# Two padded SBUF tiles cut to their used width in a single-core transformer layer

**Trace summary.** How to read it: one execution, slowest core, us unless ns; L and a number is a source line. 1 busy time by engine, 2 the same in 40 slices (tenths; PEclk the granted TensorE clock), 3 DMA queues, 4 the chain that set the end, 5 groups by cost and what they waited for, 6 DMA issues and landing times.

```text
span 1360.9 us, 18027 instructions
## 1 busy us (share of the span) xinstructions
PE 1324.1 (97%) x6648; PEld 1112.9 (82%) x6648; DVE 710.0 (52%) x880; ACT 542.0 (40%) x964; POOL 332.8 (24%) x229
## 2 busy tenths in 40 slices
PE   6999999999999978999999999999999999999998
PEld 6888888888888866788888888888888888888886
DVE  7699989898999997435113131313222222222227
ACT  5667767677777774333221112121212111111122
POOL 2111011101101000552441423232323232322331
PEclk9999999999999998999999999999999999999999
DMA  5000000000000004320020202011111111111112
GB/s 216 17 31 32 17 31 33 15 31 31 16 31 31 16 1 141 108 75 19 32 78 16 78 16 77 31 62 46 49 43 62 46 46 46 46 47 47 48 47 108
DMA packets 18340, 66.72 MB, mean 49 GB/s; under 512 B 2032, under 2 KB 2032, under 8 KB 18288
## 3 DMA queue, kind: packets, MB, share of 16 engines
q1 hardware_dynamic: 16704, 60.30, 12.5%
q10 hardware_dynamic: 1584, 5.77, 1.3%
HBM read 61.87 MB, written 4.19 MB: 49 GB/s over the span
## 4 chain that ended last, share of the span: by engine, by line
PE 94%; DVE 3%; ACT 1%; DMA 0%; issue 0%; POOL 0%; SPq 0%; DVEq 0%; POOLq 0%; ACTq 0%
PE bank L1284 12%; PE bank L1282 12%; PE bank L1286 12%; PE bank L1124 6%; PE bank L1125 6%; PE bank L1126 6%; PE bank L1350 5%; PE bank L1349 5%; PE bank L1351 5%; PE bank L1224 4%; PE bank L1198 3%; PE bank L1200 3%; PE bank L1244 2%; PE bank L1243 2%; PE bank L1172 2%; PE bank L1174 2%
## 5 line engine op out<-in xcount | busy, mean ns | idle before, releaser
L739 POOL TENSOR_TENSOR w_lo<-raw,w_hi 128x1024 fp32r<-128x1024 f32 x86 | 210.6, 2454 | 823.8 <-ACT w_hi L459 823.5
L1284 PE MATMUL bank<-hnT_lo,w_hi 128*128 128x512 f32 (+1 forms) x712 | 277.0, 389 | 0.0
L1282 PE MATMUL bank<-hnT_hi,w_hi 128*128 128x512 f32 (+1 forms) x712 | 276.8, 389 | 0.0
L1286 PE MATMUL bank<-hnT_hi,w_lo 128*128 128x512 f32 (+1 forms) x712 | 275.0, 386 | 0.0
L1029 DVE TENSOR_TENSOR sg<-bank,sg 128x512 f32<-128x512 f32 x44 | 30.4, 692 | 430.4 <-ACT sg L670 430.4
L459 ACT ACTIVATE w_hi<-raw 128x1024 fp32r<-128x1024 f32 x88 | 92.2, 1059 | 397.0 <-PE bank L1286 347.2
L934 DVE TENSOR_TENSOR_SCAN stay<-stay,diag_one 128x256 f32<-128x256 f32 (+7 forms) x128 | 180.3, 1409 | 3.7 <-ACT stay L573 3.7
L1282 PEld LDWEIGHTS bank<-hnT_hi,w_hi 128*128 128x128 f32 x712 | 133.8, 188 | 28.7
L1286 PEld LDWEIGHTS bank<-hnT_hi,w_lo 128*128 128x128 f32 x712 | 133.8, 188 | 28.2
L1284 PEld LDWEIGHTS bank<-hnT_lo,w_hi 128*128 128x128 f32 x712 | 134.0, 188 | 26.6
L1043 DVE TENSOR_TENSOR y<-bank,y 128x512 f32<-128x512 f32 x160 | 108.4, 690 | 85.1 <-PE bank L1351 77.3
(11 more groups left out here) (117 smaller groups left out, 2114.4 us busy)
## 6 DMA issues: line engine op xcount, KB each, us to landing
raw<-in_units SPq DMA_DIRECT2D x98, 512.0 KB, 3.2
acc<-in_x SPq DMA_DIRECT2D x8, 512.0 KB, 9.6
x_in<-in_x ACTq DMA_DIRECT2D x8, 512.0 KB, 3.3
out<-y SPq DMA_DIRECT2D x7, 512.0 KB, 2.6
g_pre_s<-in_mix_pre SPq DMA_DIRECT2D x1, 512.0 KB, 5.2
g_post_t<-in_mix_post ACTq DMA_DIRECT2D x1, 512.0 KB, 4.4
g_ffn_t<-in_ffn_pre ACTq DMA_DIRECT2D x1, 512.0 KB, 4.4
g_out<-in_ffn_post ACTq DMA_DIRECT2D x1, 512.0 KB, 3.7
```

What stands on the lines that cost most here:

```text
L739: nc.gpsimd.tensor_tensor(w_lo[slot], raw[:, raw_slot, :], w_hi[slot].bitcast(F32), ALU.subtract).then_inc(w_ready, 1)
L1282: nc.tensor.matmul(dst, wh, hnT_hi[:, kt, cols], start=(kt == 0 and b == 0), stop=False, skip_group_check=halves > 1)
L1284: nc.tensor.matmul(dst, wh, hnT_lo[:, kt, cols], start=False, stop=False, skip_group_check=halves > 1)
L1286: mm = nc.tensor.matmul(dst, wl, hnT_hi[:, kt, cols], start=False, stop=last, skip_group_check=halves > 1)
```

**Old kernel.**

- time, median of 3: 1363.26 us (1362.75 to 1363.61)
- the profiled execution: time, span: 1362.75 us, 1360.9 us
- PE matmul busy: 1324.1 us (97%), 6648 instructions
- PE weight loads busy: 1112.9 us (82%)
- DVE busy: 710.0 us (52%)
- ACT busy: 542.0 us (40%)
- POOL busy: 332.8 us (24%)
- granted TensorE clock, mean: 0.994

**Reference program.**

```python
def stick_breaking_mixer(h, w_qkv, w_o):
    # A[t,s] = sigmoid(z_ts) * prod_{s<j<t} (1 - sigmoid(z_tj)), z = q.k/sqrt(d)
    q, k, v = jnp.split(h @ w_qkv, 3, axis=-1)
    ...
    log_stay = jnp.where(before, jax.nn.log_sigmoid(-z), 0.0)
    log_pass = lax.cumsum(log_stay, axis=3, reverse=True) - log_stay
    a = jnp.where(before, jnp.exp(jax.nn.log_sigmoid(z) + log_pass), 0.0)
    ...
    return o @ w_o

def swiglu_ffn(h, w_gu, w_down):
    g, u = jnp.split(h @ w_gu, 2, axis=-1)
    return (jax.nn.silu(g) * u) @ w_down

# layer
hn = rmsnorm(x, ln_mix_pre[i])
x = x + rmsnorm(stick_breaking_mixer(hn, ...), ln_mix_post[i])
hn = rmsnorm(x, ln_ffn_pre[i])
x = x + rmsnorm(swiglu_ffn(hn, ...), ln_ffn_post[i])
```

**Modification.**

`mhalf`, a constant of which one column is read, is allocated with 1 column instead of 16 (4 bytes instead of 64 in each partition), and the pad behind `stay` is 4 columns instead of 16 (16 bytes instead of 64). `mhalf[:, :]` is now what `mhalf[:, 0:1]` was. The fill of `mhalf` and the zeroing of `stay` write the smaller tiles, once each. No instruction is added or taken away.

By the rounding to 32 bytes every tile behind `mhalf` starts 32 bytes earlier. `mhalf` starts at a multiple of 64 bytes, so `A`, `q_*`, `k_*`, `vT`, `V`, `stay`, all tiles of `tr`, `st` and `two` go from a multiple of 64 to 32 bytes past one. `stay` takes 9280 bytes before and 9248 after rounding, so `AT_hi` and `AT_lo` start 64 bytes earlier and stay at multiples of 64. Nothing ahead of `mhalf` moves: `hnT_*`, `acc`, `raw`, `w_hi01`, `w_lo01`, `ident`, `diag_one`.

```diff
-        mhalf = alloc(ctx, "mhalf", [P, 16])
+        mhalf = alloc(ctx, "mhalf", [P, 1])
...
-                stay = alloc(qk, "stay", [P, GROUP_W + 16])
+                stay = alloc(qk, "stay", [P, GROUP_W + 4])
...
-                nc.gpsimd.tensor_tensor(rstd[:, col:col + 1], ms[:, col:col + 1], mhalf[:, 0:1],
+                nc.gpsimd.tensor_tensor(rstd[:, col:col + 1], ms[:, col:col + 1], mhalf[:, :],
                                         ALU.pow).then_inc(rstd_done, 1)
...
-                nc.gpsimd.tensor_tensor(rstd[:, t:t + 1], ms[:, t:t + 1], mhalf[:, 0:1],
+                nc.gpsimd.tensor_tensor(rstd[:, t:t + 1], ms[:, t:t + 1], mhalf[:, :],
                                         ALU.pow).then_inc(rstd_done, 1)
```

**Estimate beforehand.** The prediction took TensorE to bound the kernel almost everywhere; with nothing removed that counts and moved starts costing TensorE nothing, the sum was 0, so it expected 1364 us, between 1361 and 1371.

**Outcome.** The kernel now needs 0.69% more time.

The kernel got slower: 1372.68 us, median of 4 (1372.12 to 1373.91), against 1363.25 us before; the ratio is 1.0069, with a 95% interval of 1.0057 to 1.0081. That is 9.4 us. The profiled execution took 1373.54 us with a span of 1370.8 us, 9.9 us more than before. The experiments further down ran beside the kernel before once more, which took 1362.97 us next to the first four and 1363.19 us next to the last two; these are medians of its fast executions, and single slow ones (such as 1656 us, with a granted clock of 0.753) are left out.

A forecast was written before the change was run, and what follows sets the result against it.

The forecast's parts named there:

- TensorE bounds the kernel, and VectorE has slack: Attention and feed-forward: TensorE busy for all 200.00 and 600.00 us; VectorE has about 18 us, or 9%, slack in attention.
- A start off a multiple of 64 bytes costs ScalarE 2 ns, and VectorE has room for more: Sigmoids into A and stay: 600 against 602 ns; VectorE could take 9% more per instruction before TensorE waits.
- The sum is 0 if TensorE's reads cost nothing more: Whole kernel: moved tiles add 0 us if TensorE's own reads of them cost no more; no change, chance 0.52.
- the term put at nothing: TensorE's own reads of the moved tiles, taken to cost nothing more, 0 us.
- The likeliest case: Whole kernel: no change in time, expected 1364 us, chance 0.52.
- two ScalarE rows: Sigmoid into A, at multiples of 64 bytes, 600 ns; into stay, 4 bytes later, 602 ns, same 512 columns.
- The way to a slower time: Matmuls reading moved tiles: 3.6 ns lost on each, together 7 us, ending at 1370 us; slower had chance 0.36.
- its estimate of about 900: Matmuls on q, o and the third ring buffer, counted at about 900 among those losing 3.6 ns.
- its 7 us: Total loss over 576 transposes, 512 products with V and about 900 more matmuls, at 3.6 ns each.
- half a line lost: Each matmul reading a moved tile loses 8 columns at 0.45 ns, or 3.6 ns.

The follow-up runs named there:

- first four: Kernel after: y and h back, 1367.35 us; third ring buffer, g_out, sg back, 1367.89 us. Kernel before: hnT 32 bytes later, 1381.04 us; mhalf 32 columns, 1357.36 us.
- last two: Kernel before with every tile 128 bytes later, 1362.88 us, and kernel before with every tile 32 bytes later, 1363.49 us.

**Why the prediction was wrong.**

The main cause of the 9.4 us: TensorE reads two operands, the stationary one that is loaded as weights and the moving one that streams past it. The change put the stationary operands of nearly two thirds of the feed-forward products, the third of the three weight buffers (w_hi2, w_lo2) and h (h_hi, h_lo), 32 bytes instead of 64 away from the moving operands (by their starts within 128 bytes), and the next product follows each such product 4.4 ns later (233.3 ns from start to start instead of 228.9). With y and h alone put back the kernel took 1367.35 us, with the third weight buffer alone (and its two neighbours g_out and sg) put back 1367.89 us; 5.0 and 4.5 us came back of 9.4. With every tile shifted by 32 bytes, so that the distances stayed and no large tile started at a multiple of 64, the kernel took 1363.49 us, the time before.

- **TensorE bounds the kernel, and VectorE has slack.** Right. TensorE is busy for all 600.00 us of the stretch from 700 to 1300 us before and after, and its waits didn't grow (5.6 us before and 5.2 after for the low part of the transposed attention weights, AT_lo). That is why a few nanoseconds on a matmul come out at the end in full.
- **A start off a multiple of 64 bytes costs ScalarE 2 ns, and VectorE has room for more.** The outcome was right: ScalarE's sigmoids took 600 ns each after the change, into A (600 before) and into stay (602 before), and VectorE's product of A and stay kept its mean (858 and 857 ns). The 2 ns were not the price of a start, as they went away with both tiles off the multiple.
- **The sum is 0 if TensorE's reads cost nothing more.** This is the step that failed: the term put at nothing measured 4.4 ns on each of about 1870 products of the feed-forward part, 8.2 of the 9.4 us. The likeliest case let two ScalarE rows stand for the engine that sets the end, and no row of TensorE was asked. The trace before held the answer. Gate and up products with the same instructions on the same shapes had 226.7 ns with two of the weight buffers and 228.9 ns with the third, and the third was the one that started 64 bytes off; the two kinds follow each other in every step of the loop. The place of a tile was already costing time in the kernel before, so to move it could not be taken as free. The windows view over single blocks would have shown the same step for the down products, whose h started 64 bytes off too: 89 matmuls in 20 us, against 90 of gate and up with the first two weight buffers.
- **The way to a slower time.** A loss on each matmul that reads a moved tile, 3.6 ns by some 2000 products, ended at 1370 us, 2.7 us short of the measured time. Its kind was right. Its list of products was not: the 576 transposes and the products with V, which it counted, kept their pace (from start to start 87.5 and 87.3 ns for the transposes; 1600 matmuls of the attention took 272.25 us before and 272.05 after). The 1056 down products, whose stationary operand h moved, were not on it by name, and its estimate of about 900 for q, o and the third weight buffer was low, as that buffer alone has 1008. So its 7 us came near the 9.4 in part by luck. The size was 4.4 ns and not 3.6. Its reason, half a line lost because a start is off a multiple of 64, fell as well, with the whole layout shifted by 32 bytes at no cost. It had a chance of 0.36, and with the 226.7 and 228.9 ns of the trace before it would have been the likeliest case; the range ended at 1371, 1.7 us too low.

The Trainium skill, "TensorE: Matmul & The Clock Gate", section "Step-by-step: what each phase is for", says that TensorE has two independent read ports into SBUF and that loading the next tile's weights takes no read bandwidth from the running matmul. If the two reads didn't touch each other in any way, the distance of their starts shouldn't matter. Here it does: the distance between matmuls was 226.7 ns with the starts equal within 128 bytes, 228.9 at 64 apart and 233.3 at 32 apart. That read bandwidth is what the two share isn't shown. The Trainium skill, "SBUF — State Buffer", section "Operand start alignment", asks that an operand start at a multiple of its element size, 4 bytes for fp32. The starts at 32 and 96 past a multiple of 128 agree with that, and with everything shifted by 32 bytes the kernel was no slower (1363.49 us against 1363.19).

What stays open. Why the distance of the starts counts was not shown; that the two reads of TensorE meet somewhere is only an argument. With hnT alone shifted by 32 bytes (1381.04 us), the down products, which don't read hnT and whose operands kept their distance, took 233.3 ns; the same addresses with hnT shifted by 128 gave 228.9. So the distance of its own starts doesn't settle the pace of a product. It isn't simply the pace of the block ahead either: with y and h alone put back the down products ran at 229.1 ns right behind blocks at 233.4. In the attention neither the narrower products after the change nor, with hnT shifted by 32, the projections of the same shape as gate and up (235.4 ns against 234.5) slowed as the feed-forward products did, and no run shows why.

**What to carry to other kernels.**

Where TensorE is the bound and long runs of 512-column products reload their weights for every matmul, try the same start within 128 bytes for the stationary and the moving tiles: in this kernel 64 bytes of pad more in front of the tiles was worth 5.6 us (1357.36 against 1362.97 us). A small constant allocated ahead of large tiles sets the place of all of them, so it isn't free to resize; pin the large tiles first. To find such a loss, compare the distance from start to start of like matmuls by the tile that they read. Busy time and waits hide it, and mean lengths show it only where a group reads one tile: those of the down products rose from 394, 392 and 388 ns to 399, 394 and 392, while the groups of gate and up, which mix all three weight buffers, rose by 1 to 3 ns.

**What the runs showed of the hardware.**

- 32-bit (fp32r) matmuls of 128x128 by 512 columns in the feed-forward loop, each with its own weight load, at a granted clock of 1.00: 226.7 ns from start to start with the operands' starts equal within 128 bytes, 228.9 ns at 64 apart, 233.3 ns with the stationary one at 32 from the moving one, 234.2 ns with it at 96 (moving at 32, stationary at 0). One exception: down products 64 apart took 233.3 ns in the kernel with hnT alone shifted by 32 bytes. The output projection followed the same steps: 227.7 ns at 0, 229.2 at 64, 233.4 at 32.
- The extra time comes in steps that differ between the three products of one split: 229.2, 231.7 and 225.8 ns at 64 apart, 231.6, 237.5 and 230.9 at 32 apart, 226.7 for all three at 0. At 32 apart with the moving operand at 32 and the stationary one at 64 all three took 233.3 to 233.4.
- The attention's pace didn't follow: 1600 of its matmuls took 272.25 us before and 272.05 us after, with its transposes at 32 instead of 64 apart.
- A shift of all tiles alike didn't count: all tiles 32 bytes later took 1363.49 us, 128 bytes later 1362.88 us, against 1363.19 us before on the same chip.
